# Issuing every second weight load of an MLP from ScalarE's DMA queue instead of SyncE's

**Profiler page.** One profiled execution on the slowest core, in us unless ns is written; L12 is line 12 of the kernel. 1 busy time (PEld: TensorE's weight loads), 2 busy tenths in 40 slices (PEclk: granted clock), 3 DMA queues, 4 the chain that ended last, 5 costly groups with the idle time before them and its releaser, 6 DMA issues.

```text
span 627.7 us, 6484 instructions; the slowest of 8 cores (623.3 to 627.7 us)
## 1 busy us (share of the span) xinstructions
PE 592.9 (94%) x2524; PEld 360.6 (57%) x2524; DVE 493.0 (79%) x417; ACT 424.0 (68%) x353; POOL 69.6 (11%) x63
## 2 busy tenths in 40 slices
PE   6899999999899999999999999999999999999993
PEld 6687656675466555556556555555544545454552
DVE  2998898877758888879879769778777777777775
ACT  3755788658666758878677677677666566556563
POOL 1381100000110000012021023014000000000001
PEclk8999999999799999999999999999999999999998
DMA  8989953648889999999999999999999999999971
GB/s 262 335 294 262 301 152 92 193 134 250 248 246 268 342 342 346 337 345 327 342 337 339 341 342 336 332 342 340 340 340 333 340 339 344 326 341 345 342 252 36
DMA packets 29102, 185.24 MB, mean 295 GB/s; under 512 B 3319, under 2 KB 3607, under 8 KB 9480
## 3 DMA queue, kind: packets, MB, share of 16 engines
q1 hardware_dynamic: 27768, 181.23, 87.5%
q0 software_dynamic: 928, 2.65, 1.8%
q10 hardware_dynamic: 376, 0.95, 0.6%
HBM read 184.04 MB, written 0.78 MB: 294 GB/s over the span
## 4 chain that ended last, share of the span: by engine, by line
PE 48%; DMA 34%; DVE 11%; ACT 4%; issue 2%; POOL 0%; ACTq 0%; DVEq 0%
DMA raw<-w_down 27%; PE ps L517 10%; PE ps L514 9%; PE ps L512 9%; PE ps L586 9%; DMA raw<-w_up 4%; DVE raw_lo L940 4%; DVE x_lo L1169 3%; PE ps L550 3%; PE ps L538 3%; ACT w_hi L727 2%; PE ps L598 2%; DMA raw<-x_cols 2%; PE ps L556 1%; DMA windows<-windows 1%
## 5 line engine op out<-in xcount | busy, mean ns | idle before, releaser
L940 DVE TENSOR_TENSOR raw_lo<-raw,w_hi 128x2048 fp32r<-128x2048 f32 x160 | 369.1, 2322 | 92.6 <-ACT w_hi L727 92.4
L727 ACT ACTIVATE w_hi<-raw 128x2048 fp32r<-128x2048 f32 x160 | 305.4, 1918 | 136.3 <-DMA raw<-w_down 72.6
L517 PE MATMUL ps<-raw_lo,f_hi 128*68 128x512 f32 x252 | 71.2, 404 | 6.7 <-DVE raw_lo L940 5.8
L517 PE MATMUL ps<-raw_lo,x_hi 128*68 128x512 f32 x256 | 70.1, 396 | 1.2 <-DVE raw_lo L940 1.1
L512 PE MATMUL ps<-w_hi,f_hi 128*68 128x512 f32 x252 | 69.3, 397 | 1.9 <-ACT w_hi L727 1.4
L512 PE MATMUL ps<-w_hi,x_hi 128*68 128x512 f32 x256 | 70.2, 396 | 0.6 <-ACT w_hi L727 0.6
L514 PE MATMUL ps<-w_hi,x_lo 128*68 128x512 f32 x256 | 70.3, 397 | 0.0
L514 PE MATMUL ps<-w_hi,f_lo 128*68 128x512 f32 x252 | 68.4, 393 | 0.0
L517 PEld LDWEIGHTS ps<-raw_lo,f_hi 128*68 128x68 f32 x252 | 30.8, 138 | 44.1 <-DVE raw_lo L940 30.2
L495 POOL TENSOR_TENSOR f_rows<-f_rows 68x512 f32<-68x512 f32 x16 | 32.8, 2078 | 193.6 <-ACT f_rows L799 193.6
L517 PEld LDWEIGHTS ps<-raw_lo,x_hi 128*68 128x68 f32 x256 | 34.9, 139 | 27.6 <-DVE raw_lo L940 5.3
(11 more groups left out here) (185 smaller groups left out, 608.1 us busy)
## 6 DMA issues: line engine op xcount, KB each, us to landing
raw<-w_up SPq DMA_DIRECT2D x64, 1024.0 KB, 20.4
raw<-w_down SPq DMA_DIRECT2D x63, 1024.0 KB, 28.9
raw<-w_in SPq DMA_DIRECT2D x16, 1024.0 KB, 7.9
raw<-w_out SPq DMA_DIRECT2D x16, 1024.0 KB, 8.0
raw<-w_ux SPq DMA_DIRECT2D x5, 1024.0 KB, 12.8
raw<-w_first SPq DMA_DIRECT2D x4, 768.0 KB, 14.0
raw<-x_cols SPq DMA_DIRECT2D x3, 1024.0 KB, 18.8
w_rg<-w_rg POOLq DMA_DIRECT2D x8, 128.0 KB, 6.0
```

The costliest lines, as they stand in the source:

```text
L517: mm = pe.matmul(ps[0:rows, bank + c, :], high, wl[:, c * BANK:(c + 1) * BANK], start=False, stop=last)
L727: act.activation(split_of(w)[0], raw_of(w), ACT.Copy).then_inc(hi_ready, 1)
L940: dve.tensor_tensor(low, raw_of(w), high.bitcast(F32), ALU.subtract).then_inc(lo_ready, 1)
```

**Timings so far.**

| What | Value |
|---|---|
| Time, median of 2 runs | 628.08 us (627.52 to 628.63) |
| The profiled execution | 629.5 us, span 627.7 us on its slowest core |
| Spans of the eight cores | 623.3 to 627.7 us |
| PE busy | 592.9 us (94%) |
| DVE busy | 493.0 us (79%) |
| ACT busy | 424.0 us (68%) |
| Read from HBM by one core | 184.04 MB, 294 GB/s over the span |
| SyncE's DMA queue (q1) | 181.23 MB, 87.5% of 16 engines' span |
| ScalarE's DMA queue (q10) | 0.95 MB, 0.6% |

**Task.**

```python
D_MODEL = 2048
D_FF = 4 * D_MODEL
...
    x = x + jnp.einsum('bte,ed->btd', y_mix, w_out)
    h2 = rmsnorm(x, norm_mlp_g)
    f = jax.nn.relu(jnp.einsum('btd,df->btf', h2, w_up))
    x = x + jnp.einsum('btf,fd->btd', f * f, w_down)
...
    y_prompt = rmsnorm(xp, norm_final_g)
```

**Patch.** From the load of up-projection unit 4 on, loads with an odd number are issued by ScalarE on its own DMA queue; SyncE skips them and issues the even ones, and the last unit as before. There are 62 such loads (49, 51, ... 171). ScalarE issues the load into the slot of unit `w - 3` right after it has split unit `w`, behind a wait for TensorE to have used unit `w - 3`; the split itself already waits for the same. The sizes, slots, order of use and semaphores of the units stay as they were.

```diff
+BY_SCALAR = [r for r in range(LOAD_OF["w", INDEX["up", 4]], LOAD_OF["w", LAST]) if r % 2 == 1]
...
         @block.sync
         def _(sp):
             def load(r):
+                if r in BY_SCALAR:
+                    return
                 if r >= RAW:
                     kind, n = LOADS[r - RAW]
...
             for w in range(TOGETHER, LAST):
                 if w not in WHOLE:
                     split_high(w)
+                freed = w - SLOTS
+                r = LOAD_OF["w", freed] + RAW
+                if freed >= 0 and r in BY_SCALAR:
+                    act.wait_ge(*used(freed))
+                    act.dma_start(raw_slot(r), source[STREAM[LOADS[r][1]][0]](STREAM[LOADS[r][1]][1])).then_inc(raw_in[r % RAW], 16)
```

**Estimate beforehand.** The prediction took DMA bytes, not issuing, to bound 200 to 610 us. It added nothing for the steady part and 2 us at the end: 628 plus 2 gives 630 us, range 624 to 641 us; within 2% 0.77.

**Outcome.** Slower: a run takes 0.81% more time than it did.

The kernel takes 633.3 us (median; 631.2 to 636.4) against 628.2 us before (626.7 to 630.8): a ratio of 1.0081, 95% interval 1.0059 to 1.0103, so 5.1 us slower. The profiled execution took 632.6 us, its slowest core (core 1, as before) 630.8 us. So the two profiles differ by 3.1 us on the same core, less than the medians do.

The account below looks back on a forecast made before the run.

Parts of the forecast that it names:

- the stretch from 200 to 610 us is bound by bytes: From about 200 to 610 us DMA engines are at least nine tenths busy at some 340 GB/s; issuing never limits.
- a second queue neither adds nor takes rate: In the steady part the second queue removes no byte or transfer and should cost nothing; a gain needs over 340 GB/s.
- ScalarE's issue leaves behind its 1.92 us split, about 6 us later than before: Steady part: ScalarE's loads leave about 6 us (two units) later; about seven units stay queued instead of nine, costing nothing.
- pairs landing together are absorbed by the 11 slots: Steady part: if the engines serve both queues alternately, units land in pairs, and 11 slots absorb that; nothing added.
- ScalarE's queue would run behind: At the end, the last whole unit may land with or after the last one; about 2 us more.
- The size of the term: End of the kernel: a 1.92 us split and 2.29 us low part behind all transfers, about 2 us more.
- the price named: About 2 us more at the end, for the last whole unit landing together with or after the last one.
- The way to a clear loss that was named: Around the output projection, late issues idle engines 1 us for some 15 units: about 643 us; slower by over 2%, 0.17.
- one term, the end: After the steady part, work left behind the end of all transfers: about 2 us, the forecast's only added time.

**Why the prediction was right in direction and near in time, and where its steps failed.**

The main cause, first: with two queues the weight units no longer land one by one in the order of use, so at the end of the stream two to four whole units, instead of one, are left to compute after the last wait for data. On four of the eight cores units that ScalarE issued landed 1.2 to 4.7 us ahead of the older SyncE units that are needed first (163 and 165 ahead of 162 and 164); there the span ended 19.7 to 20.1 us after the last load had landed, against 14.7 to 15.4 us before. On the other four the last units landed in order but two at a time, and it was 17.0 to 17.6 us. The transfers themselves came no later: on average over the cores the last load landed at 608.4 us instead of 609.5, and the span ended at 627.0 us instead of 624.7.

Runs of other kernels bear this out. With only the last 24 loads alternated the kernel took 634.6 us against 627.7 us before (ratio 1.0111, 1.0077 to 1.0145); the change itself took 633.3 us (1.0081). With those 24 given back to SyncE alone and the other 50 ScalarE loads kept it took 628.6 us (1.0015, 0.9995 to 1.0036). In that last run the alternated loads landed in order from unit 51 on, so that overtaking in the middle costs nothing rests on the landing times above and not on it.

- That the stretch from 200 to 610 us is bound by bytes, and that a second queue neither adds nor takes rate: held. The DMA engines moved about 338 GB/s from 400 to 600 us, against about 340 before, and on the slowest core the bulk of the transfers had drained at about 608.5 us in both. (That the DMA engines are nine tenths busy holds up to 596 us before; the next slice, in which the transfers end, shows 0.7.) The Trainium skill, page "DMA: Bandwidth & Descriptors", section "Issuing engines are not separate DMA queues", says that DMAs of all issuing engines run on the same 16 DMA engines and interleave, so that a second issuer saves issue time only; these rates agree.
- That ScalarE's issue leaves behind its 1.92 us split, about 6 us later than before: wrong. On the slowest core a load left at 404.59 us whose own split began only at 406.32 us. ScalarE's loads left 0.1 to 1.9 us after TensorE had freed their slot (units 61 to 167), SyncE's 0.02 us.
- That pairs landing together are absorbed by the 11 slots: held until the end. In 500 to 612 us the splits waited 45.7 us for data in 18 waits, before 43.6 us in 36. At the end there is nothing left to absorb them, which is the loss.
- That ScalarE's queue would run behind, so that the last whole unit lands together with or after the last one, at a price of 2 us: the place was right, the order was the reverse. On the slowest core the last whole unit (167) landed at 607.82 us, ahead of the unit before it (608.17 us) and of the first part of the last one (608.81 us). ScalarE's queue ran ahead: its `w_down` loads landed 20.2 us after issue, SyncE's 29.1 us. It was the shorter queue from its first load on: unit 45, issued at 212.6 us, landed at 223.6 us, and unit 44, issued by SyncE before it, at 231.6 us. On the slowest core that lead stayed at 2 to 5 us nearly to the end; why it shrank to nothing on four cores is open. The same page of the Trainium skill, section "Queues, rings and completion order", says that each DMA engine goes round-robin between the queues that have work; that a queue begun late landed its loads after 12.9 us beside one at 24.0 us agrees.
- The size of the term: 2 us expected, 5.1 us measured. A unit takes TensorE about 2.75 us at the end (25.9 us behind the last wait with four whole units, 20.4 us with two, so 5.5 us for two), and the slowest of eight cores counts, in the profile one with four. On the four cores with four units the span grew by 5.2 us on average, 4.6 us of it behind the last landing; on those with two the stretch behind the last landing grew by 2.3 us, about the price named, but because the last two whole units landed together. The two profiled executions differ by only 3.1 us because they are not typical: the one before took 629.56 us, 1.35 us above its median, the one after 632.61 us, 0.70 us below its median.
- The way to a clear loss that was named, a queue run dry while ScalarE is held by the residual and the norm: it did not show in the change (DMA share 0.99 in that stretch on the slowest core), since the loads already queued lasted. With every load given to ScalarE the queue did run dry: the share fell to 0.77 for 10 us on the slowest core. That kernel took 630.1 us (1.0035); that the gap is what it lost is not shown.

So 630 us was close because the bytes fixed nearly all of the time, and the error lay in one term, the end. There the place was foreseen and the mechanism was not; that 2 us with the order reversed still gave the right sign is partly luck.

**What to carry to other kernels.**

Where transfers are the limit, ask in which order they land, not only how fast: two queues served side by side keep their own orders, and loads on the shorter one can overtake. In the middle of a long stream spare slots hide that; at its end units that landed too early, or two at a time, are compute left behind the last byte. So let the last stretch run on one queue in the order of use. An engine that waits for compute issues nothing meanwhile; whether that costs time depends on how much is still queued.

**What the runs showed of the hardware that was not expected.**

- A load that stands behind a split in ScalarE's program need not wait for it: one left 1.73 us before its split began, while the split ahead of it (1.91 us) was running, and no gap shows between the two splits. With every load given to ScalarE, a wait of 5.67 us for other work held the loads behind it back: none left for 9.4 us.
- A queue that is begun late is not served behind the older one: 12 loads on a fresh queue landed 12.9 us after issue, while loads of the same size on the older queue took 24.0 us.
- On which queue a core ends ahead, and by how much, differs between cores of one execution: with the loads alternated from the up-projection on, ScalarE's units landed 1.2 to 4.7 us ahead of SyncE's older ones near the end on four cores, and in order, 0.1 to 1.5 us behind them, on the other four (from unit 149 on). The spans spread over 10 us instead of 4.4 us.
